# Expert items of at most 64 slots, small ones in four column groups, several items on one load of weights

**Trace summary.** How to read it: one execution, slowest core, us unless ns; L and a number is a source line. 1 busy time by engine, 2 the same in 40 slices (tenths; PEclk the granted TensorE clock), 3 DMA queues, 4 the chain that set the end, 5 groups by cost and what they waited for, 6 DMA issues and landing times.

```text
span 1435.4 us, 18681 instructions
## 1 busy us (share of the span) xinstructions
PE 1366.2 (95%) x6574; PEld 651.4 (45%) x6575; DVE 445.7 (31%) x930; ACT 350.1 (24%) x614; POOL 26.6 (2%) x72
## 2 busy tenths in 40 slices
PE   5999999999998999999999999999999999999995
PEld 2378544454443534434444544444334444445442
DVE  1115699984115212112221211212112122112123
ACT  3137611013012221212222322322123122223222
POOL 3000000001000000000000000000000000000001
PEclk9999999999999999999999999999999999999998
DMA  8433313440978897896999999999999998999994
GB/s 314 180 118 118 117 59 121 172 176 11 361 288 317 330 387 287 339 361 266 426 427 428 428 427 427 427 428 427 427 428 427 427 428 355 427 428 428 428 427 185
DMA packets 91161, 465.93 MB, mean 325 GB/s; under 512 B 8977, under 2 KB 9217, under 8 KB 43360
## 3 DMA queue, kind: packets, MB, share of 16 engines
q1 hardware_dynamic: 91136, 465.60, 79.6%
HBM read 464.52 MB, written 1.05 MB: 324 GB/s over the span
## 4 chain that ended last, share of the span: by engine, by line
PE 72%; DMA 17%; ACT 3%; DVE 3%; SPq 2%; issue 1%; POOL 0%; POOLq 0%; DVEq 0%; ACTq 0%
PE bank L719 38%; PE bank L374 19%; DMA unit<-in_w_exp_in 16%; PE bank L682 6%; PE bank L593 2%; PE bank L762 2%; PE bank L402 1%; ACT hid L1196 1%; PE bank L533 1%; PE bank L458 1%; SPq L860 1%; PE bank L560 1%; SPq L877 1%; PE bank L525 0%; ACT L1092 0%
## 5 line engine op out<-in xcount | busy, mean ns | idle before, releaser
L719 PE MATMUL bank<-unit,xs 128*64 128x512 f32 x2176 | 478.2, 595 | 17.3 <-DMA unit<-in_w_exp_in 12.4
L719 PEld LDWEIGHTS bank<-unit,xs 128*64 128x64 f32 x2176 | 154.6, 137 | 334.2 <-issue 300.4
L719 PE MATMUL bank<-unit,hs 128*64 128x512 f32 x1088 | 240.3, 595 | 0.0
L1598 DVE TENSOR_TENSOR swi<-bank,b1T 128x512 f32<-128x512 f32 x68 | 46.7, 687 | 419.3 <-PE bank L762 419.3
L719 PEld LDWEIGHTS bank<-unit,hs 128*64 128x64 f32 x1088 | 75.3, 137 | 148.4 <-issue 138.2
L1196 ACT ACTIVATE hid<-bank 128x512 f32<-128x512 f32 x68 | 40.0, 597 | 404.1 <-PE bank L719 404.1
L374 PE MATMUL bank<-weights,hT 128*128 128x512 f32 x320 | 137.7, 592 | 0.0
L682 PE MATMUL bank<-pick,h 128*128 128x128 f32 x1024 | 121.0, 277 | 1.7 <-DVE swi L1598 1.7
L682 PEld LDWEIGHTS bank<-pick,h 128*128 128x128 f32 x1024 | 118.2, 193 | 2.4 <-issue 2.3
L1339 DVE SCALAR_TENSOR_TENSOR yT_sq<-u,wdwT,yT_sq 128x256 f32<-128x256 f32 x240 | 116.4, 485 | 8.6
L1627 DVE SCALAR_TENSOR_TENSOR y_lo<-bank,slot_prob,y_hi 128x512 fp32r<-128x512 f32 x34 | 25.5, 751 | 242.5 <-ACT y_hi L1225 223.5
(11 more groups left out here) (272 smaller groups left out, 858.8 us busy)
## 6 DMA issues: line engine op xcount, KB each, us to landing
unit<-in_w_exp_in SPq DMA_DIRECT2D x248, 1024.0 KB, 16.6
unit<-in_w_exp_out SPq DMA_DIRECT2D x124, 1024.0 KB, 14.4
weights<-in_w_in SPq DMA_DIRECT2D x14, 2048.0 KB, 7.7
weights<-in_w_ada SPq DMA_DIRECT2D x12, 2048.0 KB, 10.5
weights<-in_w_gla_out SPq DMA_DIRECT2D x2, 2048.0 KB, 7.6
weights<-in_w_conv_out SPq DMA_DIRECT2D x2, 2048.0 KB, 14.9
weights<-in_w_out SPq DMA_DIRECT2D x2, 2048.0 KB, 11.4
b_ada_b<-in_b_ada SPq DMA_DIRECT2D x1, 2048.0 KB, 12.0
```

Source lines behind the costliest of these rows:

```text
L719: ins = pe.matmul(out[half * HALF_P:(half + 1) * HALF_P, :], lhs, w[:, half * NF:(half + 1) * NF], start=(k == 0), stop=(k == KT - 1), ski ...
L1598: dve.tensor_tensor(dst, banks[part][:, :].rearrange("p (j c) -> p j c", c=HALF_P), b1, ALU.add).then_inc(ht_out[blk], 1)
```

**Old kernel.**

| what | value |
|---|---|
| time, median of 3 runs | 1434.74 us (1431.59 to 1436.02) |
| the profiled execution | 1437.19 us, span 1435.4 us |
| TensorE matmul busy | 1366.2 us, 95% |
| VectorE / ScalarE busy | 445.7 us, 31% / 350.1 us, 24% |
| DMA moved | 465.93 MB, mean 325 GB/s |
| DMA in the last third of the span | about 427 GB/s, but for one slice at 355 |
| chain that ended last | PE 72%, DMA 17% |
| weight units loaded | 248 + 124, of 1 MB |
| granted TensorE clock, mean | 0.988 |

**Task.**

```python
logits = h @ w_router + b_router
top_val, top_idx = lax.top_k(logits, 4)
probs = softmax(top_val)
...
    hid = h_pad[rows] @ w1[e] + b1[e]
    y = _clamped_swiglu(hid) @ w2[e] + b2[e]
    acc.at[rows].add(y * wts[:, None])
...
x = x + gt2[:, None] * y_lat
return _rmsnorm(x, g_final)
```

**Patch.** An item holds at most 64 slots. An expert with more tokens takes several items in a row ("a turn") on one load of its weights: the weight stream runs over turns, and refills a unit once the last item of the turn before has used it. An item of at most 32 tokens runs with 32-wide column groups, four at a time; larger ones run as a block of 64 did. The gather now has the one-hot matrix as the stationary side and moves rows of 512, and four transposes turn the gathered rows. The residual is put into the accumulating banks by an identity matmul ahead of the loop, and the gate is applied per item (and to the biases once), so the end only norms.

```diff
-    SLOTS = 2 * HALF_P
+    SLOTS = HALF_P
...
+            pe.wait_ge(x1_ok, 4)
+            for t in range(LAT_TT):
+                for n in range(2):
+                    pe.matmul(bank[2 * t + n][:, :], ident[:, :], x1[:, t, n * NF:(n + 1) * NF], start=True, stop=False,
...
+            def gather(b):
+                for t in range(LAT_TT):
+                    for half in range(2):
+                        ins = pe.matmul(b[half * HALF_P:(half + 1) * HALF_P, :], pick[:, t, :], h2[:, t, half * NF:(half + 1) * NF],
+                                        start=(t == 0), stop=(t == LAT_TT - 1), skip_group_check=True)
+                ins.then_inc(rows_full, 1)
...
+            def into_hidden_small(turn):
+                for k in range(KT):
+                    pe.wait_ge(unit_landed[k], turn * 16 + 16)
+                    for q in range(QUADS):
+                        ins = pe.matmul(bank[4][q * QUAD:(q + 1) * QUAD, :], xs_of(k, QUAD), unit[k][:, q * NF:(q + 1) * NF],
+                                        start=(k == 0), stop=(k == KT - 1), skip_group_check=True)
+                    ins.then_inc(unit_used, 1)
...
+            def item_pe(i, turn, into_hidden, transpose_hid, out_of_hidden):
+                pe.wait_ge(xs_out, i + 1)
+                into_hidden(turn)
+                pe.wait_ge(y_out, i + 1)
+                transpose_weigh(i)
+                transpose_hid(i)
+                pe.wait_ge(pick_ok, i + 2)
+                gather(X_BANK)
+                pe.wait_ge(sc_out, i + 1)
+                scatter_rows()
+                turn_rows(i + 1, X_BANK)
+                pe.wait_ge(weighT_ok, i + 1)
+                pe.wait_ge(hs_ok, i + 1)
+                out_of_hidden(turn)
+            pe.wait_ge(b2_ok, 1)
...
-                    if refill is not None:
-                        sp.wait_ge(unit_used, refill * UPI + (n + 1 - UPI))
+                    if used is not None:
+                        sp.wait_ge(unit_used, used + (n + 1))
...
-            with sp.Fori(1, items) as i:
-                item_weights(sp.value_load(item_expert[0:1, bass.ds(i, 1)], min_val=0, max_val=E - 1), refill=i)
+            with sp.Fori(1, turns) as nth_turn:
+                item_weights(entry(sp, "turn_expert", nth_turn, 0, E - 1), used=entry(sp, "turn_used", nth_turn, 0, ITEMS_MAX * UPI))
...
+            dve.wait_ge(b2_in, 16)
+            dve.tensor_tensor(b2_rows[:, :], b2_rows[:, :], gt2[0:E, :], ALU.mult).then_inc(b2_ok, 1)
...
+                dve.scalar_tensor_tensor(y_all[:, :], bank[7][:, :], slot_prob[:, 0:1], gt2_rows[:, :],
+                                         ALU.mult, ALU.mult).then_inc(y_all_ok, 1)
```

More of the change, by code:

```diff
@@ L173, in build @@
     prob_tok = small("prob_tok", [P, LAT_TT, ITEM_COLS])
-    item_expert = small("item_expert", [1, ITEM_COLS + 1], I32)
-    item_wide = small("item_wide", [1, ITEM_COLS], I32)
+    TAB = dict(expert=0, turn=ITEM_COLS, turn_expert=2 * ITEM_COLS, turn_used=2 * ITEM_COLS + E)
+    TAB["items"] = TAB["turn_used"] + E
+    TAB["turns"] = TAB["items"] + 1
+    table = small("table", [1, TAB["turns"] + 1], I32)
+    item_full = small("item_full", [1, ITEM_COLS], I32)
     neg_half = small("neg_half", [P, 8])
@@ L242, in build @@
     blocks = rt("blocks", [P, ITEMS_OF_ONE, E])
-    ends = rt("ends", [P, 3, E])
-    ecol = rt("ecol", [E, 4])
+    n_items = rt("n_items", [P, E])
+    ends = rt("ends", [P, 5, E])
+    ecol = rt("ecol", [E, 6])
     one_item = rt("one_item", [E, ITEM_COLS])
+    one_turn = rt("one_turn", [E, E])
     spill = rt("spill", [1, ITEM_COLS])
@@ L324, in item_count, with turn_count, entry @@
             eng.wait_ge(items_ok, 1)
-            return eng.value_load(item_expert[0:1, ITEM_COLS:ITEM_COLS + 1], min_val=1, max_val=ITEMS_MAX)
+            return eng.value_load(table[0:1, TAB["items"]:TAB["items"] + 1], min_val=1, max_val=ITEMS_MAX)
+        def turn_count(eng):
+            eng.wait_ge(items_ok, 1)
+            return eng.value_load(table[0:1, TAB["turns"]:TAB["turns"] + 1], min_val=1, max_val=E)
+        def entry(eng, name, i, lo, hi):
+            first = TAB[name]
+            n = E if name in ("turn_expert", "turn_used") else ITEM_COLS
+            return eng.value_load(table[0:1, first:first + n][:, bass.ds(i, 1)], min_val=lo, max_val=hi)
         def front_landed(n):
@@ L584, in _, with scatter_rows @@
             na_of_late, late_done = [], []
-            def scatter_block(blk, first=False, last=False):
+            def scatter_rows(last=False):
                 for t in range(LAT_TT):
@@ L592, in scatter_block @@
                         for part in (y_hi, y_lo):
-                            ins = pe.matmul(bank[2 * t + half][:, :], scatter[rows, blk, t, :], part[rows, blk, :], start=first and part is y_hi,
+                            ins = pe.matmul(bank[2 * t + half][:, :], scatter[rows, t, :], part[rows, :], start=False,
                                             stop=last and part is y_lo, skip_group_check=True)
@@ L596, in scatter_block @@
                         ins.then_inc(acc_full, 1)
-                if blk == A and not first and not last:
+                if not last:
                     ins.then_inc(scattered, 1)
@@ L673, in _, with turn_rows @@
             pe.matmul(b[:, 2 * E:3 * E], ones[:, :], sel[:, 1, :], start=False, stop=True).then_inc(d_full, 1)
[L675 to L684, removed]
+            X_BANK, Y_BANK = bank[6], bank[7]
+            def gather(b):
[4 more added lines that the diff above has]
+                ins.then_inc(rows_full, 1)
+            def turn_rows(i, b):
+                pe.wait_ge(rows_out, i + 1)
+                for j in range(KT // 2):
+                    ins = pe.transpose(b[:, j * P:(j + 1) * P], x_rows[:, j * P:(j + 1) * P], ident[:, :])
+                ins.then_inc(xs_full, 1)
             pe.wait_ge(rank_ok, 1)
             b = d_open()
-            xs0_banks = (D_BANKS[(nd[0] - 2) % 4], b)
-            mark["xs0_banks"] = xs0_banks
+            xs0_bank = D_BANKS[(nd[0] - 2) % 4]
+            mark["xs0_bank"] = xs0_bank
             for t in range(LAT_TT):
@@ L696, in _ @@
             b = d_open()
-            pe.transpose(b[0:E, 0:P], ends[:, 0, :], ident[:, :])
-            pe.transpose(b[0:E, P:2 * P], ends[:, 1, :], ident[:, :])
-            pe.transpose(b[0:E, 2 * P:3 * P], ends[:, 2, :], ident[:, :]).then_inc(d_full, 1)
+            for n in range(4):
+                ins = pe.transpose(b[0:E, n * P:(n + 1) * P], ends[:, n, :], ident[:, :])
+            ins.then_inc(d_full, 1)
             pe.wait_ge(pick_ok, 1)
-            gather((0,), xs0_banks)
+            gather(xs0_bank)
             pe.wait_ge(one_item_ok, 1)
@@ L706, in _ @@
                 pe.matmul(b[:, (LAT_TT + t) * ITEM_COLS:(LAT_TT + t + 1) * ITEM_COLS], probT[:, t, :], one_item[:, :], start=True, stop=True)
-            for n in range(2):
-                ins = pe.matmul(b[0:1, (2 * LAT_TT + n) * ITEM_COLS:(2 * LAT_TT + n + 1) * ITEM_COLS], ecol[:, 2 + n:3 + n],
-                                one_item[:, :], start=True, stop=True)
+            first = 2 * LAT_TT * ITEM_COLS
+            for n, col in enumerate((3, 2, 4)):
+                pe.matmul(b[0:1, first + n * ITEM_COLS:first + (n + 1) * ITEM_COLS], ecol[:, col:col + 1], one_item[:, :], start=True, stop=True)
+            first += 3 * ITEM_COLS
+            for n, col in enumerate((2, 5)):
+                ins = pe.matmul(b[0:1, first + n * E:first + (n + 1) * E], ecol[:, col:col + 1], one_turn[:, :], start=True, stop=True)
             ins.then_inc(d_full, 1)
-            gather((1,), xs0_banks)
+            turn_rows(0, xs0_bank)
             pe.wait_ge(d_empty, nd[0])
@@ L721, in both_halves, with xs_of, into_hidden_full @@
                 return ins
-            def into_hidden(i, blocks):
-                banks = {A: bank[4:6], B: bank[6:8]}
+            def xs_of(k, slots):
+                return xs[:, k % (KT // 2), k // (KT // 2), 0:slots]
+            def into_hidden_full(turn):
                 late = KT - 2
@@ L730, in into_hidden @@
                     if n == 0:
[L731 to L735, removed]
+                        pe.wait_ge(unit_landed[k], turn * 16 + 16)
+                    ins = both_halves(bank[4 + n], xs_of(k, HALF_P), unit[k][:, n * UN:(n + 1) * UN], k)
                     if n == PAIRS - 1:
@@ L747, in out_of_hidden, with out_of_hidden_small, of_four, transpose_hid_full @@
                         slot = 2 * (2 * pair + r) + half
[L748 to L757, removed]
+                        ins = both_halves(Y_BANK, hs[:, slot * HALF_P:(slot + 1) * HALF_P], unit[KT + m][:, r * D:(r + 1) * D], m * ROW2 + r)
+                    ins.then_inc(unit_used, 1)
+            def out_of_hidden_small(turn):
+                for m in range(BLOCKS):
+                    pe.wait_ge(unit_landed[KT + m], turn * 16 + 16)
+                    pair, half = divmod(m, 2)
+                    for n in range(2):
```

(138 more changed lines are left out.)

189 lines of the change are left out of this document (85 added, 104 removed).

**After the run.** Faster: a run takes 1.1% less time than it did.

The changed kernel takes 1419.39 us (median of 4 runs, 1416.11 to 1422.86) against 1435.38 us before: ratio 0.9888, 95% interval 0.9847 to 0.993, so 1.1% faster. The profiled execution has a span of 1421.1 us, against 1435.4 us. TensorE's busy time fell from 1366.2 to 1225.6 us: 140.6 us of it gone, and 14.3 us of span with it.

The account below looks back on a forecast made before the run. The prediction took the weight stream as the bound nearly throughout: start at 479 us, 30 loads taking 883 us to 1362, 24 us for two-item experts to 1386, 16 us at the end, giving 1402 us, range 1382 to 1420.

Parts of the forecast that it names:

- The main cause, the weight stream: In the expert loop: tensor work falls below 29.44 us per expert, so 31 unchanged weight loads set the time nearly throughout.
- the start of the weight stream: Ahead of the loop: item 0 moves from 474.36 by an estimated 3 us; the stream starts at 479.
- Two items on one load: At three experts taking two items on one load: the stream idles, priced at 8 us each, 24 us in all.
- Half the matmul time of small items: Items of at most 32 tokens: matmul time halves if four column groups overlap as two do now.
- the forecast's way to a slower kernel: In the loop: four groups overlap no better than two, 34 items cost about 28.5 us each, ending near 1462; slower 0.07.
- The end: After the stream: last unit, y split and a final part a little shorter than 13.5 us, 16 us in all.

**Why the direction was right and the size was not.**

The forecast was 1402 us, 2.3% faster; the kernel took 1419.4 us, 1.1% faster.

**The main cause, the weight stream.** The forecast said that the stream of expert weights would set the time nearly throughout, since 31 loads stay 31 loads of 29.4 us each. That holds, and it is why 140.6 us less TensorE work moved the time by so little: with half of every reload left out, the changed kernel took 1204.7 us and the kernel before 1419.7 us, 215 us apart, where the full stream leaves 16 us. In the 450 us from 680 on, both kernels stream at 427 GB/s whatever TensorE does. What the change won is 16.4 us of stream stalls around the three experts with over 64 tokens (46.7 to 30.3 us by the landings) and 5.9 us behind the last load; what it lost is 8.0 us at the start.

**The step that failed: the start of the weight stream.** The forecast moved the first item by "an estimated 3 us for the added routing and bias passes on the vector engine", from 474.4 to about 477.4 us, and let the stream run at its full rate from 479, which puts the end of the first reload at 508.4 us. It was complete at 520.2: 11.8 us of the 19.1 us by which the span of the profiled execution (1421.1 us) missed 1402. Two terms make it up.

- The first reload was issued at 486.5 us instead of 479, because the first item started at 484.3, 10.0 us later than in the kernel before. The estimate of 3 us looked at the vector engine alone. It left out two things on TensorE: four identity matmuls that put the residual into the banks, 3.4 us ahead of the count of tokens per expert (in the kernel before, short matmuls took 1.2 us in that place), and a wait of 2.2 us for the gated biases ahead of the loop. Moving both took the kernel from 1418.2 to 1413.1 us. Another 4.4 us go with the lower granted clock in that stage (0.77 from 450 to 465 us in this profile, 0.98 in a second one), which was not foreseen. These come to 8.8 of the 10.0 us; the rest is smaller shifts of both signs.
- From its issue to its last landing the first reload took 33.7 us and not 29.4. The sum had nothing for a stream that starts from standstill, though the kernel before shows it too (35.7 us).

In the second profile of the same kernel, at the higher clock, the first item started at 477.2 us, as forecast. That is partly luck: from the router's matmul to the first item it took 23.8 us, 5.4 us more than in the kernel before, but the router's matmul came 2.6 us earlier. Its span was still 1413.8 us, 11.8 us over the forecast: 4.6 us at the end of the first reload (513.0 us), 6.5 us at the experts with two items, 0.8 us at the end. So these misses stay at either clock, and the late start of the first item adds to them when the clock is low.

**Two items on one load.** An expert with more than 64 tokens takes two items, of up to 64 tokens each, on one load of its weights. Each such expert was priced at 8 us, because its weight buffers come free only when the second item uses them. The mechanism is right: no reload is issued for 30 us while the first item finishes (526.1 to 556.3). The price was 9.0, 9.2 and 12.1 us, 6.3 us more than the 24 us in the sum. Here too the restart was missing: after the last landing the stream stood still for 6.8 to 7.5 us, and then the first buffer landed 4.7 to 4.8 us after its issue, 2.3 us more than the 2.45 us between landings in a running stream. At the third expert a full second item held the last four buffers back for 2.3 us more. With a load for every item the stalls were gone, but the three further loads made it 1476.3 us.

**Half the matmul time of small items.** The forecast expected four column groups to overlap as two do, and they do: 7.1 us for a first projection of four groups of 32 columns, against 13.97 of two groups of 64. So the forecast's way to a slower kernel, 1462 us with no gain from four groups, did not come about. A small item takes 15.9 us and a full one about 26.3 us with half of every reload left out. With all items run in the full form the kernel took 1441.0 us, no faster than before: the halved time pays only by getting TensorE sooner through an expert with two items, where the stream then stalls for 30.3 us in all instead of 49.5.

**The end.** Forecast at 16 us behind the last weight transfer, measured 17.2, and the nearness is luck: the part behind the last scatter, forecast at a little under 13.5 us, took 7.3, and what stands ahead of it (output matmuls, the split of y, the scatter) took 9.9.

**What the forecast did not see in the kernel before.** Its own stalls at the three experts with over 64 tokens were not alike: 18.9, 19.3 and 6.0 us. When the third came, TensorE was waiting for data; at the first two it was not. There the change lost 6 us. Why the third stall is the shortest in one kernel and the longest in the other was read from the traces, not tested alone; in the second profile of the changed kernel the three were 10.8, 9.1 and 10.7 us.

The Trainium skill, "DMA: Bandwidth & Descriptors", section "Where 436 GB/s comes from", puts the ceiling of the ports at 435.2 GB/s and says that transfers between HBM and SBUF are bound near 358 GB/s per core, a stack's 716 GB/s over two cores. The rows here differ from the second figure: this kernel runs on one core, and that core reads its weights at 427 to 428 GB/s for hundreds of microseconds, which is close to the first.

**What to carry to other kernels.**

Before making an engine faster, compare its time per step with the time that the step's data need to arrive: here an item took TensorE 27.4 us (from one gather to the next in the kernel before) and its weights 29.4 us, so a halved matmul could bring only what the stream's pauses and the two ends held. Cutting the bytes of each transfer in half is a cheap experiment that shows what an engine's saving would be worth without the stream. When the stream is the floor, what delays its first refill is paid at the end (here two waits of 5.6 us, worth 5.1 us), so look at what new work stands ahead of the first use of a buffer, on every engine. And count in the restart wherever the stream stands still: here the first 1 MB landed 4.7 to 5.3 us after its issue, against 2.45 us between landings in a running stream.

**What the runs showed of the hardware.**

The granted clock differed between executions of one program in the stage before the loop: over 450 to 465 us it was 0.77 in one profile of the changed kernel and 0.98 in the other, and the same four instructions took 3.63 and 1.96 us, a ratio of 1.85. The two levels of the clock are 1.2 and 2.4 GHz. Ahead of the router's matmul TensorE had stood idle for 0.74 us in both, so the wait alone doesn't tell them apart. The Trainium skill, "TensorE: Matmul & The Clock Gate", section "What's actually happening", says that the gate passes half or all of the pulses and that where it changes varies from run to run; the two profiles agree.

In the loop the clock fell too where TensorE waits for the stream (0.91 from 680 to 1130 us, 1.00 in the kernel before), and that cost nothing there, as the rate stayed at 427 GB/s. Four column groups of 32 ran in half the time of two of 64, to within 2% (7.1 and 13.97 us, each for 64 instructions).
